# All 72 chunks of the input projection as three fp32r products, with x kept as a high and a low part

**Trace summary.** One profiled execution on the slowest core, in us unless ns is written; L12 is line 12 of the kernel. 1 busy time (PEld: TensorE's weight loads), 2 busy tenths in 40 slices (PEclk: granted clock), 3 DMA queues, 4 the chain that ended last, 5 costly groups with the idle time before them and its releaser, 6 DMA issues.

```text
span 1412.7 us, 21557 instructions
## 1 busy us (share of the span) xinstructions
PE 1310.7 (93%) x8981; PEld 1022.8 (72%) x8981; DVE 756.8 (54%) x1254; ACT 376.9 (27%) x553; POOL 100.4 (7%) x116
## 2 busy tenths in 40 slices
PE   7999999999999999999999999999988999997674
PEld 5999999998788888799999985664634654653231
DVE  3889989898785385365674465112042123130227
ACT  3433333331110210353343354410012023022121
POOL 3750000000010100100100001000000000020000
PEclk9999999999999999999999999999999999998987
DMA  9444444444343633645654588999999899999993
GB/s 247 157 150 149 150 149 150 150 149 142 125 146 101 212 129 103 216 149 188 190 176 152 186 325 316 402 369 405 407 409 407 336 338 398 403 404 409 409 406 141
DMA packets 141342, 351.36 MB, mean 249 GB/s; under 512 B 21104, under 2 KB 22752, under 8 KB 141240
## 3 DMA queue, kind: packets, MB, share of 16 engines
q1 hardware_dynamic: 137432, 339.43, 66.1%
q0 software_dynamic: 3808, 10.50, 2.3%
HBM read 342.65 MB, written 7.18 MB: 248 GB/s over the span
## 4 chain that ended last, share of the span: by engine, by line
PE 71%; DVE 13%; DMA 9%; issue 3%; ACT 2%; SPq 1%; POOL 0%; DVEq 0%; ACTq 0%
PE bank L583 68%; DMA mslot<-in_w_exp_up 5%; DMA mslot<-in_w_exp_down 3%; DVE lo L1823 2%; DVE wA L1992 2%; ACT hi L1502 1%; PE bank L598 1%; DVE xpair L1998 1%; DVE wB L1999 1%; SPq L1332 1%; DVE atok L2653 1%; DVE xpair L2001 1%; DVE wA L2011 1%; DVE wB L2011 1%; DMA out<-Sf 0%
## 5 line engine op out<-in xcount | busy, mean ns | idle before, releaser
L1823 DVE TENSOR_TENSOR lo<-raw,hi 128x2048 fp32r<-128x2048 f32 x79 | 185.9, 2354 | 109.9 <-ACT hi L1502 109.5
L1502 ACT ACTIVATE hi<-raw 128x2048 fp32r<-128x2048 f32 x79 | 151.2, 1914 | 251.4 <-PE bank L583 251.4
L583 PE MATMUL bank<-XH,hi 128*128 128x264 f32 x704 | 205.5, 292 | 10.2 <-DVE lo L1823 6.0
L583 PE MATMUL bank<-XT,raw 128*128 128x264 f32 x896 | 212.5, 391 | 0.8 <-ACT GA L1599 0.8
L583 PE MATMUL bank<-XL,hi 128*128 128x264 f32 x704 | 201.3, 286 | 0.0
L583 PE MATMUL bank<-XH,lo 128*128 128x264 f32 x704 | 200.2, 284 | 0.0
L583 PEld LDWEIGHTS bank<-XT,raw 128*128 128x128 f32 x896 | 167.4, 191 | 32.0 <-issue 4.1
L583 PE MATMUL bank<-mslot,Xg 128*32 128x512 f32 (+1 forms) x1024 | 140.5, 636 | 30.5 <-DMA mslot<-in_w_exp_up 30.5
L583 PEld LDWEIGHTS bank<-XH,hi 128*128 128x128 f32 x704 | 133.6, 190 | 17.1 <-issue 8.7
L583 PEld LDWEIGHTS bank<-XL,hi 128*128 128x128 f32 x704 | 133.7, 190 | 0.0
L583 PEld LDWEIGHTS bank<-XH,lo 128*128 128x128 f32 x704 | 133.4, 189 | 0.0
(11 more groups left out here) (440 smaller groups left out, 2116.9 us busy)
## 6 DMA issues: line engine op xcount, KB each, us to landing
raw<-in_w_in SPq DMA_DIRECT2D x72, 1024.0 KB, 5.1
mslot<-in_w_exp_gate SPq DMA_DIRECT2D x128, 512.0 KB, 10.3
mslot<-in_w_exp_up SPq DMA_DIRECT2D x128, 512.0 KB, 12.0
mslot<-in_w_exp_down SPq DMA_DIRECT2D x60, 1024.0 KB, 14.0
raw<-in_w_out SPq DMA_DIRECT2D x16, 1024.0 KB, 5.0
mslot<-in_w_ple_gate SPq DMA_DIRECT2D x16, 1024.0 KB, 14.3
raw<-in_w_branch_b SPq DMA_DIRECT2D x8, 1024.0 KB, 5.0
raw<-in_w_branch_a SPq DMA_DIRECT2D x8, 1024.0 KB, 5.1
```

What stands on the lines that cost most here:

```text
L583: return nc.tensor.matmul(out, w, x, start=start, stop=stop)
L1502: nc.scalar.activation(hi[:, s % RH, :], raw[:, n % RD, :], ACT.Copy).then_inc(hi_done, 1)
L1823: v.tensor_tensor(lo[:, n % RD, :], raw[:, n % RD, :], hi[:, s % RH, :].bitcast(F32), ALU.subtract).then_inc(lo_done, 1)
```

**Timings so far.**

| | before |
|---|---|
| time, median of 3 runs | 1416.13 us (1415.57 to 1417.81) |
| span of the profiled execution | 1412.7 us |
| TensorE busy | 1310.7 us (93%) |
| VectorE busy | 756.8 us (54%) |
| ScalarE busy | 376.9 us (27%) |
| `XT,raw` matmuls (chunks 44 to 71) | 896 records from 332.4 to 606.4 us |
| `lo` subtractions | 79 of full size, 185.9 us |

**Computes.**

```python
z = x @ w_in            # 2048 x 9216: S5 input, q, f, i, out-gate (1024 each), gate_a, gate_b (2048 each)
y_a = s5_mixer(u_a, ...)          # diagonal SSM, scan over the positions, GELU, GLU
y_b = hgrn2_mixer(q, f, i, g, ...)  # gated linear recurrence, 8 heads of 128 x 128
merged = sigmoid(gate_a) * (y_a @ w_branch_a) + sigmoid(gate_b) * (y_b @ w_branch_b)
h = layer_norm(ALPHA * x + merged @ w_out)
x_new = layer_norm(ALPHA * h + hierarchical_moe(h) + sigmoid(h @ w_pg) * (p @ w_pp))
```

**Change tried.** Every chunk of w_in is split, so TensorE forms three fp32r products per tile everywhere. x is kept as XH and XL alone; VectorE writes XL directly from the transposed bank (it was a GpSimd subtraction from a copy of x), and adds the two up again behind chunk 76 for the residual. The rows of gate_b lie in buffers that the recurrence has finished with, so ScalarE waits for it four times. The S5 steps are 1.36 chunks apart from first to last; they were 1.3 apart for the first 24, then 0.75. The gated recurrence is still spread from the end of the S5 steps to chunk 72.

```diff
-SPLIT_IN = 11
-def is_split(n):
-    return n < 4 * SPLIT_IN or n >= N_GLU
...
-    GB = at("GB", R_GAB + KD * NT * 4, [P, KD, NT])
-    XH = at("XH", R_GAB, [P, KD, NT], F32R)
-    XL = at("XL", R_GAB + KD * NT * 4, [P, KD, NT], F32R)
+    GBL = at("GBL", router_at, [P, 4, NT])
+    def GB(J):
+        return (IV, FG, Q, GBL)[J // 4][:, J % 4, :]
+    XH = at("XH", R_XT, [P, KD, NT], F32R)
+    XL = at("XL", R_GAB, [P, KD, NT], F32R)
...
         def s5_time(tau):
-            return 13 + 1.3 * tau if tau < 24 else 43.75 + 0.75 * (tau - 23)
+            return 13 + 1.36 * tau
...
-                        if xh is None:
-                            ins = mm(bank[m][:, 0:NT], raw[:, slot, cols], xraw[:, kx], first, stop)
-                        else:
-                            ins = mm3(bank[m][:, 0:NT], hi[:, hslot, cols], lo[:, slot, cols],
-                                      xh[:, kx], xl[:, kx], first, stop)
+                        ins = mm3(bank[m][:, 0:NT], hi[:, hslot, cols], lo[:, slot, cols],
+                                  xh[:, kx], xl[:, kx], first, stop)
...
                 elif c < 4:
+                    sp.wait_ge(x_whole, 4)
                     sp.wait_ge(a_lo, 9)
...
-            for k in range(KD):
-                side_read(pool, ("x", k))
-                nc.gpsimd.tensor_tensor(XL[:, k, :], XT[:, k, :], XH[:, k, :].bitcast(F32),
-                                        ALU.subtract).then_inc(xt_done, 1)
...
-                if c + 1 < 4 * SPLIT_IN:
-                    high(c + 1)
+                high(c + 1)
...
+                        if J == 5 * KW + KD:
+                            act.wait_ge(misc_ready, misc["sv", 0][0] + 1)
+                        if J == 5 * KW + KD + 4:
+                            act.wait_ge(h_new, HG)
+                        if J == 5 * KW + KD + 8:
+                            act.wait_ge(misc_ready, misc["os", 0, HG - 1][0] + 1)
+                        if J == 5 * KW + KD + 12:
+                            act.wait_ge(h_scread, 32)
...
-                v.tensor_copy(XT[:, k, :], b[:, 0:NT]).then_inc(read, 1)
+                v.tensor_tensor(XL[:, k, :], b[:, 0:NT], XH[:, k, :].bitcast(F32), ALU.subtract).then_inc(read, 1)
...
-                if c + 1 < 4 * SPLIT_IN:
-                    low(c + 1)
+                low(c + 1)
...
+                if N_BB <= n < N_BB + 4:
+                    js = slice(4 * (n - N_BB), 4 * (n - N_BB) + 4)
+                    v.tensor_tensor(XT[:, js, :], XH[:, js, :].bitcast(F32), XL[:, js, :].bitcast(F32),
+                                    ALU.add).then_inc(x_whole, 1)
```

More of the change, by code:

```diff
@@ L86 @@
 N_IN, N_GLU, N_BB, N_BA, N_O, N_END = 0, 72, 76, 84, 92, 108
-SPLIT_IN = 11
-def is_split(n):
-    return n < 4 * SPLIT_IN or n >= N_GLU
-def split_count(n):
-    return n if n <= 4 * SPLIT_IN else (4 * SPLIT_IN if n <= N_GLU else n - N_GLU + 4 * SPLIT_IN)
 def build(nc, t, outs):
@@ L164, in build, with GB4 @@
     G = at("G", R_Z + 4 * ZSZ, [P, KW, NT])
-    GA = at("GA", R_GAB, [P, KD, NT])
-    GB = at("GB", R_GAB + KD * NT * 4, [P, KD, NT])
-    XH = at("XH", R_GAB, [P, KD, NT], F32R)
-    XL = at("XL", R_GAB + KD * NT * 4, [P, KD, NT], F32R)
+    GA = at("GA", R_GAB + KD * NT * 4, [P, KD, NT])
+    GBL = at("GBL", router_at, [P, 4, NT])
+    assert router_at + 4 * NT * 4 <= sigtmp_at
+    def GB(J):
+        return (IV, FG, Q, GBL)[J // 4][:, J % 4, :]
+    def GB4(blk):
+        return (IV, FG, Q, GBL)[blk][:, 0:4, :]
+    XH = at("XH", R_XT, [P, KD, NT], F32R)
+    XL = at("XL", R_GAB, [P, KD, NT], F32R)
     raw = at("raw", R_RAW, [P, RD, 2048])
@@ L231, in build @@
     YBL = at("YBL", R_AR + 5 * ZSZ, [P, KW, NT], F32R)
-    MH = at("MH", R_Z + ZSZ, [P, KD, NT], F32R)
+    MH = at("MH", R_Z, [P, KD, NT], F32R)
     ML = at("ML", R_Z + 3 * ZSZ, [P, KD, NT], F32R)
@@ L352, in build @@
         chain = sem("vector_chain")
-        xh_done, xt_done = sem("x_high_done"), sem("x_split_done")
+        xh_done, x_whole = sem("x_high_done"), sem("x_whole_again")
         a_hi, a_lo, a_raw = sem("act_high"), sem("act_low"), sem("act_raw")
@@ L603, in _, with dense_chunk @@
                 pe.wait_ge(misc_read[b], uses[b])
-            def dense_chunk(n, blk, nk, kq, last_kq, xh, xl, xraw, slot, hslot, ahead=None):
+            def dense_chunk(n, blk, nk, kq, last_kq, xh, xl, slot, hslot, ahead=None):
                 for m in range(4):
@@ L834, in _ @@
                 if c < 4:
[L835 to L842, removed]
+                    for k in range(4 * c, 4 * c + 4):
+                        stored(("x", k))
+                pe.wait_ge(lo_done, c + 1)
+                dense_chunk(c, c // 4, 4, c % 4, c % 4 == 3, XH, XL, c % RD, c % RH, steps_of_quarter)
             def dense(n0, n1, blk0, kqs, xh, xl, after=None, parts=(0, 0)):
@@ L848, in dense @@
                         pe.wait_ge(a_lo, parts[0] + kq)
-                    pe.wait_ge(lo_done, split_count(n) + 1)
-                    dense_chunk(n, blk, 4, kq, kq == kqs - 1, xh, xl, None, n % RD, split_count(n) % RH)
+                    pe.wait_ge(lo_done, n + 1)
+                    dense_chunk(n, blk, 4, kq, kq == kqs - 1, xh, xl, n % RD, n % RH)
                     if after is not None and kq == 1 and blk > blk0:
@@ L1495, in high @@
             def high(n):
-                s = split_count(n)
                 act.wait_ge(landed[n % RD], 16 * (n // RD + 1))
[L1499 to L1502, removed]
+                if n >= RH:
+                    act.wait_ge(chunk_used, n - RH + 1)
+                nc.scalar.activation(hi[:, n % RH, :], raw[:, n % RD, :], ACT.Copy).then_inc(hi_done, 1)
             def hgrn(hg, p):
@@ L1583, in _ @@
                             bulk(YGH[:, 4 * i:4 * i + 4, :], U[:, 4 * i:4 * i + 4, :], (gelu_done, 1))
-                if c == N_GLU - 1:
-                    high(N_GLU)
                 if c % 4 == 3:
@@ L1593, in _ @@
                             act.wait_ge(blk_ready, 2)
-                        if z == 5 and j == 0:
-                            act.wait_ge(chunk_used, 4 * SPLIT_IN)
+                        if J == 5 * KW + KD:
[6 more added lines that the diff above has]
+                            act.wait_ge(h_scread, 32)
                         dst = (U, Q, FG, IV, G)[z][:, j] if z < 5 else (
-                            GA[:, J - 5 * KW] if J < 5 * KW + KD else GB[:, J - 5 * KW - KD])
+                            GA[:, J - 5 * KW] if J < 5 * KW + KD else GB(J - 5 * KW - KD))
                         func = {0: ACT.Copy, 1: ACT.Silu, 3: ACT.Copy, 4: ACT.Silu}
@@ L1610, in _ @@
                     js = slice(4 * ((n - N_BA) // 2 - 1), 4 * ((n - N_BA) // 2))
+                    if n == N_BA + 2:
+                        act.wait_ge(a_lo, 5)
                     bulk(MH[:, js, :], GA[:, js, :], (a_raw, 2 + (n - N_BA) // 2))
@@ L1819, in low @@
             def low(n):
-                s = split_count(n)
-                dve.wait_ge(hi_done, s + 1)
-                v.tensor_tensor(lo[:, n % RD, :], raw[:, n % RD, :], hi[:, s % RH, :].bitcast(F32),
+                dve.wait_ge(hi_done, n + 1)
+                v.tensor_tensor(lo[:, n % RD, :], raw[:, n % RD, :], hi[:, n % RH, :].bitcast(F32),
                                 ALU.subtract).then_inc(lo_done, 1)
@@ L2271, in _ @@
                                             ALU.subtract).then_inc(a_lo, 1)
-                if c == N_GLU - 1:
-                    low(N_GLU)
             dve.wait_ge(a_hi, 3)
@@ L2498, in _ @@
                     v.memset(told, 0.0).then_inc(a_raw, 1)
+                if N_BB <= n < N_BB + 4:
+                    js = slice(4 * (n - N_BB), 4 * (n - N_BB) + 4)
+                    if n == N_BB:
+                        dve.wait_ge(chunk_used, N_GLU)
+                    v.tensor_tensor(XT[:, js, :], XH[:, js, :].bitcast(F32), XL[:, js, :].bitcast(F32),
+                                    ALU.add).then_inc(x_whole, 1)
                 if N_BB <= n < N_BA and n % 2 == 1:
@@ L2502, in _ @@
                         summed(dve, BLK_BB + J // 4, m)
-                        v.tensor_tensor(GB[:, J, :], bank[m][:, 0:NT], GB[:, J, :], ALU.mult).then_inc(
+                        v.tensor_tensor(GB(J), bank[m][:, 0:NT], GB(J), ALU.mult).then_inc(
                             acc_read[m], 1)
@@ L2514, in _ @@
                         dve.wait_ge(acc_read[m], BLK_BA + blk + 1)
-                    v.tensor_tensor(GA[:, js, :], GA[:, js, :], GB[:, js, :], ALU.add).then_inc(a_raw, 1)
+                    v.tensor_tensor(GA[:, js, :], GA[:, js, :], GB4(blk), ALU.add).then_inc(a_raw, 1)
                 if N_O + 4 < n < N_END and (n - N_O) % 4 == 1:
@@ L2522, in _ @@
                         summed(dve, BLK_O + J // 4, m)
+                        if J == 0:
+                            dve.wait_ge(x_whole, 4)
                         v.scalar_tensor_tensor(out=XT[:, J, :], in0=XT[:, J, :], scalar=ALPHA,
```

**After the run.** The edit cost 3.1% of the run time.

The changed kernel takes 1462.08 us (median of 4 runs, 1460.07 to 1463.66) against 1416.97 us, a ratio of 1.0308 with a 95% interval from 1.0284 to 1.0331. The span of the profiled execution is 1456.5 us, 43.8 us more than before.

The account below looks back on a forecast made before the run. TensorE was taken as the limit up to the gated recurrence, VectorE within it: 323 us plus 167 us make 490 against 507 us, 17 us saved. Predicted 1399 us, range 1385 to 1414; faster 0.80.

Parts of the forecast that it names:

- TensorE's saving: Per unsplit chunk of w_in, 48 fp32r matmuls replace 32 fp32 ones: about 1.0 us a chunk, 28 us in all.
- 318 us of work: S5 stretch from 100 us to the gated recurrence: TensorE needs 318 us, 323 with the gaps of before.
- VectorE's amount of work: Gated recurrence with 15 chunks: VectorE needs 161 us against TensorE's 151, so VectorE becomes the limit there.
- with its waits I put 167: Length forecast for the gated recurrence: VectorE's 161 us of work, put at 167 us with its waits.
- The way to a slower kernel: Gated recurrence, a chain between TensorE, ScalarE and VectorE, stretches to about 192 us; kernel ends at 1424 us; slower 0.11.
- Its second half: Part of the slower-kernel case in the gated recurrence: ScalarE holds banks for the new gate buffers; no size of its own.

**Why the prediction was wrong.**

The prediction was 1399 us, 17 us faster than before; the kernel became 45 us slower.

**TensorE's saving was right where nothing interferes.** It was read from two clean chunks, 7.12 us in plain fp32 against 6.13 us as three fp32r products. For the stretch from 100 us to the recurrence TensorE was given 318 us of work and was busy for 316.61. The recurrence was forecast to start at 423 us and started at 425.9; TensorE's idle time in these stages of before, 7.15 us, had been added as 5.

**VectorE's amount of work was right too.** 161 us were forecast for it in the stretch of the recurrence; it was busy for 161.16 us.

**The step that failed is "with its waits I put 167".** It took the busier engine's sum for the length of the stretch and added 6 us for waits, with no row behind them. The stretch took 225.3 us, 58 us more: VectorE was busy for 72% of it and idle for 64 us, and TensorE busy for 76%. The way to a slower kernel that the prediction named, recurrence and low parts stretching each other to 192 us, was the right kind of mechanism, priced at less than half: it stopped at 1424 us. Its second half, ScalarE holding banks for the new gate rows, was not found: TensorE's waits for ScalarE in the stretch are 0.6 us in all, and with ScalarE's four waits for room kept, but the last 16 chunks of w_in left unsplit, the kernel took 1417.05 us.

**The main cause of the slowdown is that the split and the recurrence steps are serial in VectorE's queue and wait for each other through TensorE, with only one chunk of distance.** A high part waits for a chunk to be used up, the low part for the high part, the steps for the low part, and TensorE, in the middle of the next chunk, for the steps: 1.92 + 2.29 us for the split, 4 us of steps and 7.7 us of TensorE make a turn of 16.2 us, where a chunk alone is 6.13 us. Shown by undoing it: with the parts formed two chunks ahead and the low part behind the steps (half of gate_a is overwritten to make the room), the stretch fell from 225.3 to 194.7 us, and the kernel from 1462.08 to 1433.69 us, with 154.38 us of VectorE's work still in the stretch. Only the order, the low part behind the steps, gave 212.4 us, and then the low part is waited for (35 us); only the distance gave 233.5 us, in an execution 10.6 us over that kernel's median of 1466.37 us. With the chunks of the recurrence not split at all (the low part of x left out there, TensorE on plain fp32) it was 186.7 us, and the 1417.05 us of that kernel are 45 us under the changed one.

The Trainium skill's page "PSUM — Partial Sum Buffer", section "Engine vs sequencer instructions", says that the queues of ScalarE, VectorE and GpSimd are strictly first in, first out. The trace agrees: VectorE stood idle for 40.1 us of the stretch ahead of low parts whose high part was missing, and the steps came behind them.

**The clock made the waits dearer.** Behind one such gap, from 464 to 468 us of the trace, the granted clock was 0.50 of full (1.2 GHz), and 1.00 again at 474 us; over the stretch the granted clock was 0.86, before 0.99. The 1297 matmuls took 172.22 us of busy time; almost the same list with fewer gaps, at 0.92, took 160.26 us. The clock goes with the waits from kernel to kernel: 0.99 where TensorE was idle for 4 us of the stretch, 0.96 with 14 us, 0.92 with 34 us, 0.86 with 53 us. So it is read as a consequence of the waits and not as a second cause; no run changed the clock by itself. The Trainium skill's page "TensorE: Matmul & The Clock Gate", section "HAM oscillation — how this bites in real kernels", describes a loop whose waits, there for a DMA, send the array back to its lower clock in every turn. This trace agrees for the turn shown, with 10 matmuls in 2 us behind the gap and 19 before it, where the wait is for VectorE; behind the wait that ended at 454.58 us the clock was still 1.00.

**Fewer chunks for the recurrence had a share, but were not the main cause.** With the old pace of the S5 steps put back and all chunks split, the recurrence had 21 chunks again and took 228.0 us, and the kernel 1444.72 us. That is 17.4 us less than with the new pace, and still 28 us more than before the change. This share and the 28.4 us of the loop cannot be added: with more chunks TensorE also waited less in each of them. Old pace and repaired loop together were not tried.

Some of the miss is left when the split is gone: 186.7 us against the 167 forecast. There TensorE's own work was 172.75 us, and 14 us were idle; how much of that comes from the 15 chunks was not tried by itself.

Most of the 58 us is thus accounted for in steps: about 31 go with the loop (225.3 to 194.7), 8 more when no part is formed in the stretch at all, which also takes 28 us of work off VectorE, and some 20 stay open. The steps are differences between kernels, not shares of one trace.

**What to carry to other kernels.**

Busy sums tell whether work fits, not whether it fits in that order: before work is put at the head of an in-order queue, follow what it waits for and who waits behind it, and look whether the ring closes through the engine that was meant to stay full. Where it closed here, a buffer more helped only together with an order that lets the dependent steps pass. And where the granted clock falls behind a gap in TensorE, as here, count the gap twice: for the wait, and for the lower clock behind it.

**What was not expected of the hardware.**

How much of the time a wait costs after it is over. TensorE was busy for 0.42 us between 464 and 468 us, the granted clock was 0.50 from 468 to 472 us, and the 40 matmuls behind the gap took 7.68 us; the 40 behind another wait, from 454.58 us, where the clock was 1.00, took 4.93 us. From 100 to 400 us, with TensorE busy for 295.67 us, the mean clock was 1.00.
